# Where the dt products of L2 and A stand, who copies A's five halo tokens, and behind which blocks B's last normalised rows are made

## The chip, the cores and the metric

The kernel runs on the 8 cores of one Trainium2 chip. The time is that of the slowest core, in device microseconds (us). A core has TensorE (PE; PEld is its weight load), VectorE (DVE), ScalarE (ACT), GpSimd (POOL) and SyncE (SP), each with its own stream of instructions, which meet at semaphores. There is no exchange between cores: each computes half a prompt and 16 short sequences.

## The reference

One layer: an input projection, a gated mixer and a state-space mixer (SSD), an output projection, then a convolutional FFN. What the change touches is the input of the first part:

```python
h = rms_norm(x, p["norm_mix_pre"])
proj = h @ p["w_in"]            # [u | v | z | x,B,C | dt]
xbc, new_conv = causal_depthwise_conv(xbc, conv_state, conv_w, conv_b)   # 4 taps
dt = jax.nn.softplus(dt_raw + dt_bias)
a = -jnp.exp(a_log)
da_cs = jnp.cumsum(dt * a)      # inside chunks of 128 tokens
```

`dt * a` is the decay of the state. The convolution needs the three tokens ahead of a piece, so each piece carries a few tokens of the piece before it, its halo.

## The kernel before

A core has 1024 tokens ahead of its own (L1 and L2, 512 each, of which only the SSD state is wanted), then its own: A (510 tokens and a halo) and B (514 tokens, and 128 of the short sequences). The stages follow each other in every engine's program: n1, L1, L2, then for A and again for B x (the x, B, C columns), z, s (SSD), g (gate) and w (output projection), then up, and down twice. An engine may run one stage ahead of the others.

**x units.** L1 and L2 have 20 x units each, A and B 24. A unit is 128 columns of `w_in`: 16 or 32 matmuls into PSUM (L499; two units to a block of weights), two passes of ScalarE (L1260, L1265, into `cacc` and `caccb`), two taps of VectorE (L1777), an addition on GpSimd (L2440) and a silu on ScalarE (L1298). In L1 and L2 a transposition follows (L555), a copy of it by VectorE scaled by dt (L1807, event `evT`, into `xdl`), and a product with B (L571, L574), the state, which ScalarE copies out (L1317 in L1, L1322 and L1323 in L2, event `Stl`). These run two and three units late, so the last ones (`pe_lite_tail`: transpositions 18 and 19, states 17 to 19) stand behind the first three units of the next stage. The state product of a unit waits for `Stl` of the unit before it, since both use one bank.

**dt.** `pe_dt` makes dt of all tokens: 64 matmuls of 32 columns (80 for B, L448), into bank 5. Transpositions 5 to 17 of L1 and L2 use bank 5 too, hence its wait for `evT` of unit 17. VectorE adds the bias (`dve_dtr`, L1743), ScalarE makes the softplus, VectorE multiplies by a (`dve_da`, L1750, L1752, event `da`), and TensorE sums `da` up behind unit 2 (`pe_decay`).

**Normalisation ahead.** `h` of a stage is made during the stages ahead: L2's (tile `hL`) during L1, A's (`hA`) during L2, B's (`hB`) during A's w stage, in two pieces of 256 tokens and 16 rows (L1732, event `hT`), B also in a third of 128. `hA` begins with five tokens that are L2's last; `h7` is the last 128 tokens of L2, which the v products of A read.

**Order.** It is written out by hand. During A's w stage a table says behind which of the 16 output blocks (L1001) VectorE makes which rows of `hB`, as block: (piece, first row, end):

```python
NOUT = {3: (2, 0, 8), 4: (2, 8, 16), 8: (0, 0, 4), 9: (0, 4, 8), 10: (0, 8, 12), 11: (0, 12, 16),
        12: (1, 0, 4), 13: (1, 4, 8), 14: (1, 8, 12), 15: (1, 12, 16)}
```

GpSimd's queue in L2 reads, at units 18 and 19: addition 18, the copies into `hA` and `h7`, a state update, a load of weights, addition 19. SyncE waits for B's `hT` before it loads `sconv`, and for block 15 before it loads A's residual rows (`xr`).

## Time and profile before

| | us |
|---|---|
| median of 3 timed runs | 2503.87 |
| lowest and highest of them | 2446.57, 2804.76 |
| the profiled execution | 2433.96 |
| its span, slowest core (core 5) | 2432.4 |
| spans of the 8 cores | 2420.1 to 2432.4 |
| mean granted TensorE clock of the cores | 0.979 to 0.982 |

The profiled execution is one run of its own, recorded with all instructions; its span goes from the first to the last instruction of a core. Bracketed times in its timeline are what an engine stood idle just before, with the instruction that ended it. The granted clock is 1.00 at 2.4 GHz and 0.50 at 1.2 GHz. Rows are of core 5 unless said otherwise.

### The profile page before, as it was taken

To read this page: it belongs to the slowest core of one execution; us is meant where nothing else is said; L and a number is where in the kernel's file an instruction comes from. 1 tells how busy PE (TensorE), PEld (TensorE's weight loads), DVE (VectorE), ACT (ScalarE), POOL (GpSimd) and SP (SyncE) were. 2 spreads that over 40 slices of the span, in tenths; PEclk is the share of its full clock that TensorE was granted. 3 is DMA by queue.
4 is the path that set the end of the run, shared out by engine and by line. 5 is a ranking of instruction groups with operands and counts; after the bars stand their busy time and mean duration, and the time that the engine had idled before them with its cause. 6 is when DMAs were issued, how large, how long until landed. Compare 5 with 4: busy or idle time off the path is not lost.

```text
span 2432.4 us, 44549 instructions; the slowest of 8 cores (2420.1 to 2432.4 us)
## 1 busy us (share of the span) xinstructions
PE 2267.8 (93%) x15841; PEld 1461.0 (60%) x15841; DVE 1335.6 (55%) x2711; ACT 881.4 (36%) x1622; POOL 672.9 (28%) x753
## 2 busy tenths in 40 slices
PE   5888999988999899888999999999999999999995
PEld 4467887557446565556676445555555676446763
DVE  4668433675335834774421796888888985000113
ACT  3666543652226644652211442333333332111111
POOL 0336632560002833651100320222221310110223
PEclk8999999999999999999999999999999999999998
DMA  8776787665986976856597999566655986987996
GB/s 195 148 167 116 122 160 134 103 147 161 187 161 128 204 144 111 131 156 213 118 187 150 193 185 189 136 165 164 147 135 136 198 169 128 179 152 126 175 191 184
DMA packets 83337, 382.58 MB, mean 157 GB/s; under 512 B 9648, under 2 KB 18224, under 8 KB 57904
## 3 DMA queue, kind: packets, MB, share of 16 engines
q0 software_dynamic: 43952, 283.27, 63.8%
q1 hardware_dynamic: 34560, 79.68, 11.1%
q10 hardware_dynamic: 4608, 16.78, 1.7%
q8 instruction: 131, 2.15, 0.4%
q14 instruction: 86, 0.70, 0.1%
HBM read 576.35 MB, written 61.42 MB: 262 GB/s over the span
## 4 chain that ended last, share of the span: by engine, by line
PE 72%; DVE 9%; DMA 6%; issue 5%; ACT 4%; POOL 2%; DVEq 0%; SPq 0%; ACTq 0%; POOLq 0%
PE psum L1060 24%; PE psum L1001 10%; PE psum L1083 10%; PE psum L499 6%; PE psum L701 5%; PE psum L640 5%; PE psum L879 4%; DMA t_x1r<-x_A 2%; DMA t_wslot<-w_down 1%; DMA x_B<-t_mo 1%; DVE t_caccb L1777 1%; PE psum L1103 1%; DVE t_fa L2253 1%; DMA t_wslot<-w_in 1%; DVE t_hL L1732 1%
## 5 line engine op out<-in xcount | busy, mean ns | idle before, releaser
L1060 PE MATMUL psum<-t_h,t_wslot 128*128 128x324 bf16 (+2 forms) x4224 | 698.7, 327 | 4.7 <-DVE t_fa L2264 3.9
L1060 PEld LDWEIGHTS psum<-t_h,t_wslot 128*128 128x128 bf16 x4224 | 410.4, 97 | 292.5 <-issue 9.7
L1083 PE MATMUL psum<-t_actT,t_wslot 128*128 128x321 bf16 (+1 forms) x1936 | 323.9, 329 | 7.8 <-DMA t_wslot<-w_down 6.1
L1618 ACT ACTIVATE t_fa<-psum,t_cpk 128x510 f32<-128x510 f32 (+2 forms) x264 | 175.9, 671 | 425.0 <-PE psum L1060 312.8
L1083 PEld LDWEIGHTS psum<-t_actT,t_wslot 128*128 128x128 bf16 x1936 | 188.5, 97 | 143.6 <-issue 12.1
L1001 PE MATMUL psum<-t_mix,t_wslot 128*128 128x321 bf16 (+1 forms) x1536 | 255.8, 329 | 1.8 <-issue 1.8
L1001 PEld LDWEIGHTS psum<-t_mix,t_wslot 128*128 128x128 bf16 x1536 | 150.6, 98 | 105.3 <-issue 4.3
L2320 DVE TENSOR_TENSOR t_accf<-t_accf,t_sqf 128x510 f32<-128x510 f32 (+2 forms) x32 | 23.8, 744 | 322.8 <-ACT t_sqf L1646 322.8
L2253 DVE SCALAR_TENSOR_TENSOR t_fa<-psum,t_cpk,t_fa 128x510 f32<-128x510 f32 (+2 forms) x264 | 150.3, 569 | 78.7 <-ACT t_fa L1618 77.7
L2440 POOL TENSOR_TENSOR t_cacc<-t_cacc,t_caccb 128x512 f32<-128x512 f32 (+2 forms) x88 | 117.1, 1331 | 213.2 <-DVE t_caccb L1777 123.3
L2264 DVE SCALAR_TENSOR_TENSOR t_fa<-psum,t_cpk,t_fa 128x510 f32<-128x510 f32 (+2 forms) x264 | 150.3, 569 | 18.3
L2430 POOL DMA_DIRECT2D t_wslot<-w_up x62 | 34.8, 561 | 442.6 <-PE psum L1060 396.6
L1642 ACT COPY t_fo<-psum 128x321 f32<-128x321 f32 (+1 forms) x48 | 23.0, 480 | 317.1 <-PE psum L1083 290.4
L499 PE MATMUL psum<-t_hL,t_wslot 128*128 128x258 bf16 (+2 forms) x896 | 133.5, 306 | 0.0
L1777 DVE SCALAR_TENSOR_TENSOR t_cacc<-psum,t_cpk,t_cacc 128x512 f32<-128x512 f32 (+2 forms) x88 | 65.7, 747 | 113.1 <-ACT t_caccb L1265 62.1
L499 PE MATMUL psum<-t_hB,t_wslot 128*128 128x322 bf16 (+1 forms) x768 | 109.5, 302 | 8.8 <-DVE t_caccb L1777 8.8
L2430 POOL DMA_DIRECT2D t_wslot<-w_down x64 | 34.1, 533 | 278.9 <-PE psum L1083 233.6
L1260 ACT ACTIVATE t_cacc<-psum,t_cpk 128x512 f32<-128x512 f32 (+2 forms) x88 | 70.7, 804 | 110.1 <-PE psum L499 100.9
L499 PEld LDWEIGHTS psum<-t_hL,t_wslot 128*128 128x128 bf16 x896 | 86.6, 99 | 35.4 <-issue 0.6
L499 PEld LDWEIGHTS psum<-t_hB,t_wslot 128*128 128x128 bf16 x768 | 74.2, 98 | 44.3 <-issue 13.9
L2183 DVE TENSOR_TENSOR t_accw<-t_accw,t_sqw 128x512 f32<-128x512 f32 (+1 forms) x30 | 22.8, 759 | 123.2 <-ACT t_sqw L1567 123.1
L499 PE MATMUL psum<-t_hA,t_wslot 128*128 128x259 bf16 (+1 forms) x768 | 88.0, 276 | 1.3 <-DVE t_caccb L1777 1.3
(314 smaller groups left out, 3553.4 us busy)
## 6 DMA issues: line engine op xcount, KB each, us to landing
t_wslot<-w_up POOLq DMA_DIRECT2D x62, 1024.0 KB, 10.5
t_wslot<-w_in POOLq DMA_DIRECT2D x60, 1024.0 KB, 10.2
t_wslot<-w_down POOLq DMA_DIRECT2D x64, 704.0 KB, 8.8
t_wslot<-w_out POOLq DMA_DIRECT2D x32, 1024.0 KB, 12.0
t_wslot<-w_v POOLq DMA_DIRECT2D x16, 1024.0 KB, 9.9
t_wslot<-w_ub POOLq DMA_DIRECT2D x16, 1024.0 KB, 7.1
t_sj<-sstT POOLq DMA_DIRECT2D x32, 512.0 KB, 10.8
o_sst_s<-t_sj ACTq DMA_DIRECT2D x32, 512.0 KB, 6.6
```

The source lines that it names most:

```text
L499: o = pe.matmul(psf[:, r0:r0 + n], W[:, (half * 16 + k) * 128:(half * 16 + k + 1) * 128], H[g][:, k, c0:c0 + n], start=(k == 0), stop=(k = ...
L640: o = pe.matmul(bk[:, 0:n], W[:, kk * 128:(kk + 1) * 128], H[g][:, k, c0:c0 + n], start=(k == 0), stop=(k == 15))
L701: o = pe.matmul(bk, h[:, k, c0:c0 + 128], W[:, (k % 8) * 512:(k % 8 + 1) * 512], start=(k == 0), stop=(k == 15))
L879: o = pe.matmul(bk[:, 0:n], W[:, kk * 128:(kk + 1) * 128], H[g][:, k, c0:c0 + n], start=(k == 0), stop=(k == 15))
L1001: o = pe.matmul(bk[:, 0:n], W[:, k * 128:(k + 1) * 128], mix[g][:, k, c0:c0 + n], start=(i == 0), stop=(i == 31))
L1060: o = pe.matmul(bk[:, 0:n], W[:, kk * 128:(kk + 1) * 128], h[:, k, c0:c0 + n], start=(k == 0), stop=(k == 15))
L1083: o = pe.matmul(bk[ck][:, 0:n], W[:, k * 128:(k + 1) * 128], actT[g][:, kk, c0:c0 + n], start=(kk == 0), stop=(kk == 43))
L1618: a.activation(fa[q][z][:, o0:o0 + w], pb("fconv", g, c, z, ck)[:, 2:2 + w], AF.Identity, bias=fcw[:, ch, 3:4], scale=fcw[:, ch, 2:3]).the ...
L1777: o = v.scalar_tensor_tensor(out, src, w(3 - d), out, MUL, ADD)
L2253: v.scalar_tensor_tensor(out, bk[:, 1:1 + npr], w(1), out, MUL, ADD).then_inc(dq.h, dq.ev())
L2264: o = v.scalar_tensor_tensor(out, bk[:, 0:npr], w(0), out, MUL, ADD)
L2440: pl.tensor_tensor(cacc[u % 3][:, o:npr], cacc[u % 3][:, o:npr], caccb[g][u % 2][:, o:npr], ADD).then_inc(po.h, po.ev("conv", g, c))
```

## The change

- In L2 and A the dt products stand behind the first x unit and the tail of the stage before, no longer ahead of them. The first x unit now waits for the normalised input itself. On VectorE `dve_dtr` stands behind the taps of unit 0, and `dve_da` behind those of unit 1. L1 and B keep their order.
- The five halo tokens of `hA` are copied by VectorE at unit 3 of L2, no longer by GpSimd at unit 18. `h7` stays on GpSimd; A's s stage waits for it, no longer A's x stage.
- The last 16 rows of `hB` are made as 6, 5 and 5 behind blocks 12 to 14, no longer as 4 behind each of 12 to 15.

```diff
--- before.py
+++ after.py
@@ -577,7 +577,10 @@
     BEHIND = {"L2": "L1", "A": "L2"}
 
     def pe_lite(pe, g):
-        pe_dt(pe, g)
+        if g == "L1":
+            pe_dt(pe, g)
+        else:
+            pe.wait_ge(dq.h, dq.of("hT", g, 1))
         for u in range(20):
             if g == "L1" and u < 4:
                 if u >= 2:
@@ -592,6 +595,8 @@
                     pe_wdone()
             if g in BEHIND and u < 3:
                 pe_lite_tail(pe, BEHIND[g], u)
+                if u == 0:
+                    pe_dt(pe, g)
             if u == 2:
                 pe_decay(pe, g)
             for p in range(2):
@@ -610,8 +615,10 @@
 
     def pe_xmain(pe, g):
         if g == "A":
-            pe.wait_ge(po.h, po.of("hA"))
-        pe_dt(pe, g)
+            pe.wait_ge(dq.h, dq.of("hA"))
+            pe.wait_ge(dq.h, dq.of("hT", g, 1))
+        else:
+            pe_dt(pe, g)
         for u in range(24):
             if u % 2 == 0:
                 W = pe_w(pe)
@@ -620,6 +627,8 @@
                 pe_wdone()
             if g in BEHIND and u < 3:
                 pe_lite_tail(pe, BEHIND[g], u)
+                if u == 0:
+                    pe_dt(pe, g)
             if u == 2:
                 pe_decay(pe, g)
             if u == 4:
@@ -708,6 +717,7 @@
         pe.wait_ge(de.h, de.of("z", g, 14, 1))
         if g == "A":
             pe.wait_ge(aq.h, aq.of("etot", g))
+            pe.wait_ge(po.h, po.of("h7"))
         else:
             pe.wait_ge(aq.h, aq.of("rs", "x", "A"))
             pe.wait_ge(aq.h, aq.of("Ejx"))
@@ -1167,7 +1177,7 @@
     NADD = {0: [(2, 1)], 1: [(2, 2), (2, 3)], 4: [(0, 1)], 5: [(0, 2)], 6: [(0, 3)], 9: [(1, 1), (1, 2)], 10: [(1, 3)]}
     NRS = {3: 2, 8: 0, 12: 1}
     NOUT = {3: (2, 0, 8), 4: (2, 8, 16), 8: (0, 0, 4), 9: (0, 4, 8), 10: (0, 8, 12), 11: (0, 12, 16),
-            12: (1, 0, 4), 13: (1, 4, 8), 14: (1, 8, 12), 15: (1, 12, 16)}
+            12: (1, 0, 6), 13: (1, 6, 11), 14: (1, 11, 16)}
 
     def act_nsq(a, g, p, k):
 
@@ -1810,13 +1820,19 @@
 
     def dve_lite(v, g):
         nxt = {"L1": "L2", "L2": "A"}[g]
-        dve_dtr(v, g)
+        if g == "L1":
+            dve_dtr(v, g)
         for u in range(20):
             if g in BEHIND and u < 2:
                 dve_evT(v, BEHIND[g], 18 + u)
             dve_taps(v, g, u)
-            if u == 0:
+            if g == "L2" and u == 0:
+                dve_dtr(v, g)
+            if u == (1 if g == "L2" else 0):
                 dve_da(v, g)
+            if g == "L2" and u == 3:
+                v.wait_ge(dq.h, dq.of("hT", "L2", 1))
+                v.tensor_copy(hA[:, :, 0:5], hL[:, :, 1019:1024]).then_inc(dq.h, dq.ev("hA"))
             if u == 4:
                 v.wait_ge(aq.h, aq.of("etot", g))
                 v.tensor_tensor(flat(sm[g], 2, 4), flat(sm[g], 2, 4), flat(sm[g], 0, 4), MUL).then_inc(dq.h, dq.ev())
@@ -1857,12 +1873,15 @@
     CST_U = 5
 
     def dve_xmain(v, g):
-        dve_dtr(v, g)
+        if g == "B":
+            dve_dtr(v, g)
         for u in range(24):
             if g in BEHIND and u < 2:
                 dve_evT(v, BEHIND[g], 18 + u)
             dve_taps(v, g, u)
-            if u == 0:
+            if g == "A" and u == 0:
+                dve_dtr(v, g)
+            if u == (1 if g == "A" else 0):
                 dve_da(v, g)
             if CST_U <= u < CST_U + 10 and (u - CST_U) % 2 == 0:
                 dve_csT(v, g, (u - CST_U) // 2)
@@ -2460,8 +2479,7 @@
             pool_conv(pl, g, u)
             if g == "L2" and u == 18:
                 pl.wait_ge(dq.h, dq.of("hT", "L2", 1))
-                pl.tensor_copy(hA[:, :, 0:5], hL[:, :, 1019:1024]).then_inc(po.h, po.ev())
-                pl.tensor_copy(h7[:, :, :], hL[:, :, 896:1024]).then_inc(po.h, po.ev("hA"))
+                pl.tensor_copy(h7[:, :, :], hL[:, :, 896:1024]).then_inc(po.h, po.ev("h7"))
             if g == "L2" and u >= 8:
                 pool_St7(pl, u - 8)
             if g == "L2" and u == 4:
```

On TensorE, from L2's last state product into A's second x unit. Before:

```order
L574 MATMUL psum<-t_xdl,t_BtL 128x128
L448 MATMUL psum<-t_wdt,t_hA 128x32 [waits stage_end_act,stage_end_dve,stage_end_pool,pool_step,dve_step,dve_evac]
L448 MATMUL psum<-t_wdt,t_hA 128x32 x63
L499 MATMUL psum<-t_hA,t_wslot 128x259 [waits w_loaded0,dve_evac]
L499 MATMUL psum<-t_hA,t_wslot 128x259 x15
L499 MATMUL psum<-t_hA,t_wslot 128x258 x16
L555 MATMUL psum<-t_identb,t_xsl 128x128 [waits act_step,dve_evac]
L555 MATMUL psum<-t_identb,t_xsl 128x128 x3
L571 MATMUL psum<-t_xdl,t_BtL 128x128 [waits dve_evac,act_step]
L571 MATMUL psum<-t_xdl,t_BtL 128x128 x2
L574 MATMUL psum<-t_xdl,t_BtL 128x128
L499 MATMUL psum<-t_hA,t_wslot 128x259 [waits dve_evac]
```

Now:

```order
L574 MATMUL psum<-t_xdl,t_BtL 128x128
L499 MATMUL psum<-t_hA,t_wslot 128x259 [waits stage_end_act,stage_end_dve,stage_end_pool,dve_step,w_loaded0,dve_evac]
L499 MATMUL psum<-t_hA,t_wslot 128x259 x15
L499 MATMUL psum<-t_hA,t_wslot 128x258 x16
L555 MATMUL psum<-t_identb,t_xsl 128x128 [waits act_step,dve_evac]
L555 MATMUL psum<-t_identb,t_xsl 128x128 x3
L571 MATMUL psum<-t_xdl,t_BtL 128x128 [waits dve_evac,act_step]
L571 MATMUL psum<-t_xdl,t_BtL 128x128 x2
L574 MATMUL psum<-t_xdl,t_BtL 128x128
L448 MATMUL psum<-t_wdt,t_hA 128x32 [waits dve_step,dve_evac]
L448 MATMUL psum<-t_wdt,t_hA 128x32 x63
L499 MATMUL psum<-t_hA,t_wslot 128x259 [waits dve_evac]
```

The dt products and the first unit with its tail have changed places; the wait for `pool_step` is gone, and that for VectorE's `evT` (in `dve_evac`) stays with dt. L2's start has the same exchange.

On VectorE, the rows of B's normalisation (L1732, now L1742) between the running sums of blocks 12 to 15 (L2183, now L2202), and the first instructions of B's x stage. Before:

```order
L2183 TENSOR_TENSOR t_accw<-t_accw,t_sqw 128x512 [waits act_evac,dve_step]
L1732 SCALAR_TENSOR_TENSOR t_hB<-t_xst,t_cpk,t_nrs 128x256 [waits act_step]
L1732 SCALAR_TENSOR_TENSOR t_hB<-t_xst,t_cpk,t_nrs 128x256 x3
L2183 TENSOR_TENSOR t_accw<-t_accw,t_sqw 128x512 [waits act_evac,dve_step]
L1732 SCALAR_TENSOR_TENSOR t_hB<-t_xst,t_cpk,t_nrs 128x256 x4
L2183 TENSOR_TENSOR t_accw<-t_accw,t_sqw 128x512 [waits act_evac,dve_step]
L1732 SCALAR_TENSOR_TENSOR t_hB<-t_xst,t_cpk,t_nrs 128x256 x4
L2183 TENSOR_TENSOR t_accw<-t_accw,t_sqw 128x512 [waits act_evac,dve_step]
L1732 SCALAR_TENSOR_TENSOR t_hB<-t_xst,t_cpk,t_nrs 128x256 x4
L1743 TENSOR_TENSOR t_dtr<-psum,t_cpk 128x160 [waits stage_end_pe,stage_end_act,stage_end_pool,small_mm_done]
```

Now:

```order
L2202 TENSOR_TENSOR t_accw<-t_accw,t_sqw 128x512 [waits act_evac,dve_step]
L1742 SCALAR_TENSOR_TENSOR t_hB<-t_xst,t_cpk,t_nrs 128x256 [waits act_step]
L1742 SCALAR_TENSOR_TENSOR t_hB<-t_xst,t_cpk,t_nrs 128x256 x5
L2202 TENSOR_TENSOR t_accw<-t_accw,t_sqw 128x512 [waits act_evac,dve_step]
L1742 SCALAR_TENSOR_TENSOR t_hB<-t_xst,t_cpk,t_nrs 128x256 x5
L2202 TENSOR_TENSOR t_accw<-t_accw,t_sqw 128x512 [waits act_evac,dve_step]
L1742 SCALAR_TENSOR_TENSOR t_hB<-t_xst,t_cpk,t_nrs 128x256 x5
L2202 TENSOR_TENSOR t_accw<-t_accw,t_sqw 128x512 [waits act_evac,dve_step]
L1753 TENSOR_TENSOR t_dtr<-psum,t_cpk 128x160 [waits stage_end_pe,stage_end_act,stage_end_pool,small_mm_done]
```

Nothing stands behind the sum of block 15 any more but B's first own instruction.

## Rows read from the trace of the kernel before

**Rows 1.** The page, parts 1 and 5: busy us (share) xinstructions; group | busy, mean ns.

```profile
PE 2267.8 (93%) x15841; PEld 1461.0 (60%) x15841; DVE 1335.6 (55%) x2711; ACT 881.4 (36%) x1622; POOL 672.9 (28%) x753
...
L1777 DVE SCALAR_TENSOR_TENSOR t_cacc<-psum,t_cpk,t_cacc 128x512 f32<-128x512 f32 (+2 forms) x88 | 65.7, 747 | 113.1 <-ACT t_caccb L1265 62.1
```

**Rows 2.** Timeline, core 5, start of L2: start us, us, engine, line, [idle before].

```profile
138.36 2.35 DVE L1732 SCALAR_TENSOR_TENSOR t_hL<-t_xst,t_cpk,t_nrs 128x256 bf16<-128x256 f32 x4
...
141.95 0.67 DVE L1807 TENSOR_TENSOR t_xdl<-psum,t_sm 128x512 bf16<-128x512 bf16 x1
...
142.77 1.82 PE L448 MATMUL psum<-t_wdt,t_hL 128*128 128x32 bf16 x64 [3.70 <-DVEq L360]
...
144.12 0.25 ACT L1317 COPY t_St<-psum 128x128 f32<-128x128 f32 x1
...
144.43 4.88 PE L499 MATMUL psum<-t_hL,t_wslot 128*128 128x258 bf16 x32
...
149.59 3.71 PE L499 MATMUL psum<-t_hL,t_wslot 128*128 128x258 bf16 x32
...
153.14 0.39 PE L555 MATMUL psum<-t_identb,t_xsl 128*128 128x128 bf16 x4
```

**Rows 3.** Busy time by stretches, core 5: engines, PEclk, DMA.

```profile
245.40:250.80 5.40, 5.40 (x39) 4.00 (x36) 0.29 (x1) 0.95 (x3) 4.14 (x9) 0.64 0.76 126
...
741.10:751.40 10.30, 10.30 (x72) 6.88 (x69) 2.45 (x6) 3.09 (x10) 0.00 (x0) 0.85 0.79 212
```

**Rows 4.** Timeline, core 5, start of A's x stage.

```profile
240.73 0.28 POOL L2463 COPY t_hA<-t_hL 128x80 bf16<-128x80 bf16 x1
240.92 1.89 POOL L2464 COPY t_h<-t_hL 128x2048 bf16<-128x2048 bf16 x1
...
242.87 0.68 DVE L1807 TENSOR_TENSOR t_xdl<-psum,t_sm 128x512 bf16<-128x512 bf16 x1
...
243.69 1.88 PE L448 MATMUL psum<-t_wdt,t_hA 128*128 128x32 bf16 x64 [2.88 <-POOL t_Sb L2451]
...
245.25 1.28 POOL L2440 TENSOR_TENSOR t_cacc<-t_cacc,t_caccb 128x512 f32<-128x512 f32 x1
...
245.41 5.58 PE L499 MATMUL psum<-t_hA,t_wslot 128*128 128x259 bf16 x32
...
247.35 0.27 ACT L1323 COPY t_Q<-psum 128x128 f32<-128x128 f32 x1
...
251.27 3.71 PE L499 MATMUL psum<-t_hA,t_wslot 128*128 128x259 bf16 x32
```

**Rows 5.** Timeline, core 5, end of block 15, start of B's x stage.

```profile
707.28 27.95 PE L1001 MATMUL psum<-t_mix,t_wslot 128*128 128x512 bf16 x128
...
730.24 1.67 DVE L1732 SCALAR_TENSOR_TENSOR t_hB<-t_xst,t_cpk,t_nrs 128x256 bf16<-128x256 f32 x4
...
739.00 2.30 PE L448 MATMUL psum<-t_wdt,t_hB 128*128 128x32 bf16 x80 [3.77 <-DVEq L360]
...
751.40 1.02 PE L1039 MATMUL psum<-t_accw,t_c 128*128 128x512 f32 x2
...
782.76 17.71 PE L499 MATMUL psum<-t_hB,t_wslot 128*128 128x322 bf16 x128 [0.77 <-DVE t_caccb L1777]
```

**Rows 6.** Timeline, TensorE, L1 stage: first core 4, then core 5.

```profile
78.61 1.97 PE L429 MATMUL psum<-t_nq,t_c 128*128 128x256 f32 x8 [2.03 <-ACT t_xsl L1298]
...
81.22 2.98 PE L429 MATMUL psum<-t_nq,t_c 128*128 128x256 f32 x8 [2.03 <-ACT t_xsl L1298]
```

**Rows 7.** Timeline, VectorE, core 5, in L2 and in A's x stage.

```profile
153.84 1.27 DVE L1752 TENSOR_TENSOR t_sm<-t_sm,t_arep 128x128 f32<-128x128 f32 x1
...
169.24 1.23 DVE L1721 TENSOR_TENSOR t_nq<-t_nq 128x1024 f32<-128x1024 f32 x1 [3.12 <-ACT t_nq L1186]
...
255.75 0.34 DVE L1752 TENSOR_TENSOR t_sm<-t_sm,t_arep 128x128 f32<-128x128 f32 x1
```

**Rows 8.** DMA issues, 690 to 800 us: KB each, median us to landing.

```profile
t_sconv<-sconvT SPq DMA_DIRECT2D x1, 576.0 KB, 9.1
```

## Prediction

> **What bounds the kernel now.** I read four views, in this order. The page's busy table first: TensorE is busy for 93% of the span and no other engine for more than 60%, so a change gains only where TensorE stands still or runs at its lower clock [rows 1]. Then, with the diff beside it, the timeline around the three places it touches: the starts of L2, of A's x stage and of B's x stage. The reader is to see in each the idle time in brackets on the dt products (L448) and who ends it. At L2 TensorE stands 3.70 us [rows 2], at A 2.88 us [rows 4], at B 3.77 us [rows 5]. Then the busy table by stretches, for the granted clock: the x units behind these pauses ran at a mean clock of 0.64 (A) and 0.85 (B) instead of 1.00 [rows 3]. Last, two single rows for what pauses do to the clock [rows 6] and what VectorE and GpSimd do to each other [rows 7], and one landing [rows 8]. At most 10.35 us of pause and some 4.5 us of lower clock stand at these places, 0.6% of the span.
>
> **L2's start.** Before, TensorE waits for the copy behind transposition 17 of L1 (VectorE L1807, 141.95 + 0.67 = 142.62), since dt writes the bank from which that copy reads. The x unit now goes first and needs only L2's second normalised piece, which ends at 138.36 + 2.35 = 140.71; the order of the banks asks for L1's units 16 and 17, read long before. From a releaser's end to TensorE's start I take the 0.15 us of this place (142.62 to 142.77). So unit 0 starts at 140.86, 1.91 us earlier than dt did. Then each step at full clock: 3.55 us to the next transposition (149.59 to 153.14), 0.45 for the tail of L1, and 1.66 for dt (142.77 to 144.43). Unit 1 starts at 146.5 instead of 149.59: 3.1 us, of which 1.9 are pause and 1.2 the lower clock of unit 0, which took 4.88 [rows 2]. The tail's state product wants ScalarE's copy of the state before it, done at 144.37 [rows 2]; TensorE comes to it at 144.6, so it just passes.
> Whether 1.8 us of remaining pause still lowers the clock isn't shown here: two cores each had a pause of 2.03 us at the same instruction, and one ran the next eight products in 1.97 us, the other in 2.98 [rows 6]. If it falls, up to 1.9 us are lost on the units behind (A's unit 0 took 5.58 instead of 3.71 [rows 4]). I take full clock, since 1.8 is below 2.03, and keep 1.2 as the lower end.
>
> **A's start.** The change takes away the wait for GpSimd's copies (240.92 + 1.89 = 242.81), but they weren't last: L1807 ended at 242.87 + 0.68 = 243.55 and TensorE started at 243.69 [rows 4]. With the x unit first both go, and unit 0 starts straight behind L2's last state product, at 240.8. It ends at 244.3, and the transposition behind it finds its input, L2's silu of unit 18, written long before. The next instruction is the state product of L2's unit 17. It waits for ScalarE's copies of the state product before it (L1322, L1323), which ScalarE has queued behind the silu of unit 19, which waits for GpSimd's addition of unit 19 (L2440, 245.25), which GpSimd has queued behind the same 1.89 us copy of h7, a state update and a weight load. Of that chain the change removes only the copy of five tokens, 0.19 us from its start to the next one's. So the last of ScalarE's copies ends at 247.35 + 0.27 - 0.19 = 247.43 and TensorE goes on at 247.6: it stands 2.9 us again, now behind unit 0 instead of ahead of it. Before, this row was no wait, because TensorE came to it only at the end of unit 0, 0.2 us ahead of 251.27.
> Behind the pause come 0.2 us of state product, 1.72 of dt (243.69 to 245.41) and unit 1. If the clock falls as it did, unit 1 takes the 5.4 us that unit 0 took (245.41 to 251.27, less the tail's 0.45), and unit 2 starts at 247.6 + 0.2 + 1.7 + 5.4 + 0.45 = 255.35, against 255.27 before (251.27 + 3.55 + 0.45): minus 0.1 us. If it stays up, 1.8 us are won. The pause is as long as the one that lowered it, so I take -0.1, with 1.8 as the upper and -0.5 as the lower end.
>
> **The later `da`.** dtr and da move behind the first and second taps; decay behind unit 2 needs them. ScalarE's softplus (a table load and four operations, with dtr ahead of them some 2.9 us, an estimate) runs beside unit 1's 3.55. From the end of unit 1: ScalarE's two passes and then VectorE's two taps, 0.75 us each and 1.45 a pair [rows 1], first operation of da 0.3, second 0.34 [rows 7], so 3.6 us, while TensorE has 0.45 + 3.55 + 0.3 = 4.3: no wait. But GpSimd's addition starts at the end of the same taps, and beside it the second operation took 1.27 us instead of 0.34 [rows 7]: then 4.5 us against 4.3, a wait of 0.2 at each of the two places. I take 0.2 at each. The Trainium skill (SBUF — State Buffer, section Who interferes with whom) says that a VectorE instruction with two SBUF inputs and a GpSimd instruction that reads SBUF exclude each other for a whole instruction, whichever starts first. By that rule the collision is certain where da follows the taps; by the quick row it would cost nothing and the sum be 0.4 us better.
>
> **The five tokens on VectorE.** One copy more at L2's unit 3. An L1732 pass over 256 columns took 1.67 / 4 = 0.42 us, and the copy is smaller; VectorE stood 3.12 us just there [rows 7]. Nothing; without that cover 0.4 us. v products wait for h7 much later: nothing.
>
> **B's start.** The last 16 rows of B's normalisation go as 6, 5 and 5 behind blocks 12 to 14 instead of four times 4. One row is 0.42 us. Behind block 14 the first four began at 730.24; five end at 732.3, while TensorE ends block 15 at 707.28 + 27.95 = 735.23 [rows 5]. The margin is 2.9 us. A block takes 7.0 us (27.95 / 4), and VectorE has one sum and four rows in it, so one or two more rows (0.42 and 0.83 us) delay nothing. dt then starts at once, at 735.2, instead of at 739.00: 3.8 us. dt is 2.14 (739.00 to 741.14). Two units behind it took until 751.40, so 10.26; at full clock four take 17.71, two 8.86 [rows 5]. The chain mean comes at 735.2 + 2.14 + 8.86 = 746.2 instead of 751.40: 5.2 us. If dt's narrow products alone let the clock fall, only 3.8 remain; L1's, at full clock between wide units, had no such effect that I could see, so I take 5.2 less 0.1. The SyncE queue releases its sconv load with the normalisation, so some 6 us earlier, and the residual loads with TensorE's block 15, so 3.5 us earlier; weights for the first eight units are already issued. Landing took 9.1 us [rows 8], so sconv is there at 741.6, before ScalarE wants it behind unit 0 and its first passes, at 741.7 + 1.5.
>
> **Sum.** L2 3.1 - 0.2, A -0.1 - 0.2, B 5.1: 7.7 us. All behind it is issued relative to TensorE and moves along. Against the profiled execution's 2433.96: **2426 us**. The ends are 1.0 - 0.7 + 3.8 = 4.1 and 3.1 + 1.8 + 5.2 = 10.1, so 2424 to 2430. The three timed runs lie higher, 2446.57 at the least and 2503.87 in the median; less the same sum they would be 2439 and 2496.
>
> **Rivals.**
> 1. *A's pause goes altogether* (the change does all it aims at): GpSimd's addition 19 is early enough. Then unit 1 of A starts at 240.8 + 3.55 + 0.45 + 1.72 = 246.5, 4.8 us earlier, and the sum is 12.5: 2421. Against it stands the chain of rows above; it needs 3 us of slack that no row has. 7%.
> 2. *The pauses move, here and elsewhere, and the clock stays low*: at L2 the shorter pause lowers it as before, and at B dt's 80 narrow products do. 1.0 - 0.7 + 3.8, or less where VectorE's order holds B up: 0 to 4 us, around 2432. For it: rows 6 show that 2 us can do. 17%.
> 3. *Slower: the residual loop of B's x stage.* SyncE loads a row into one of four slots, GpSimd adds it in order ahead of its next convolution, and TensorE waits for the taps behind. Started earlier, its loads meet other weight traffic. It decides when a landing takes longer than four units, 4 x 4.43 = 17.7 us; each microsecond over it is paid by 12 later rows in groups of four, so 6 us over cost 18, less 7.7 won: 2444. Against it: a landing of 9.1 us at this place [rows 8]. 4%.
> 4. *The change does something else*, a run to run shift over 10 us included: 4%.
> Forecast (4 to 10 us won): 68%.
>
> **How the numbers follow.** A measurement of this kernel can tell some 2% from no change, and the sum is 0.3%. The range takes in rivals 1 and 2 and the median of the timed runs less the sum, since I can't tell by which of them the time will be given: 2417 to 2498; the forecast's own range on the profile is 2424 to 2430. Faster by over 2%: 3%. Within: 94%. Slower: 3%.
>
> **What would show it.** L2: pause ahead of the first x unit 1.8 us, and clock 1.00 behind it. A: no pause ahead of the first L499, one of 2.9 us ahead of L571, released by ScalarE's copies; a mean clock well under 1 in unit 1. Decay products (L458 to L468) with an idle of 0.1 to 0.4. B: dt within 0.2 us of block 15, units at 4.43. I am wrong if A's L571 has no pause, or if the clock behind B's dt is below 1.

## The result, and the profile after

| | before | after |
|---|---|---|
| timed executions | 9 | 9 |
| median, us | 2503.87 | 2437.18 |
| lowest and highest | 2441.38, 2808.27 | 2435.2, 2796.99 |
| the profiled execution | 2433.96 | 2436.25 |

The ratio is **0.9966**, with a 95% interval of 0.9953 to 0.998: the change wins 0.34%, about 8 us. Executions in which the cores of one die ran over 1% longer at a lower clock, or that took over 1.5% longer than the kernel's fastest, are left out of this and every ratio below; in the kernel before these are five of nine, which is why its median says little; the other four lie from 2441.38 to 2446.9. The profiled execution of the changed kernel is slower than that of the kernel before, though the pauses at the three places became shorter in sum.

First the cores of the changed kernel: span and mean granted clock.

```profile
core 0: 2411.6 us, clock 0.986
...
core 3: 2434.7 us, clock 0.982
```

One program, the same sizes of data, and 23 us between two cores of one execution; the time is the slowest of eight such spans.

TensorE and VectorE at L2's start, core 5 (start us, us, engine, line; idle before it in brackets). It answers to [rows 2]; L1732 is now L1742.

```profile
136.09 2.35 DVE L1742 SCALAR_TENSOR_TENSOR t_hL<-t_xst,t_cpk,t_nrs 128x256 bf16<-128x256 f32 x4
...
138.91 3.71 PE L499 MATMUL psum<-t_hL,t_wslot 128*128 128x258 bf16 x32 [2.10 <-DVE t_hL L1742]
...
142.90 1.75 PE L448 MATMUL psum<-t_wdt,t_hL 128*128 128x32 bf16 x64
...
144.50 3.71 PE L499 MATMUL psum<-t_hL,t_wslot 128*128 128x258 bf16 x32
...
151.60 1.95 PE L499 MATMUL psum<-t_hL,t_wslot 128*128 128x257 bf16 x16 [1.18 <-issue]
152.49 1.27 POOL L2459 TENSOR_TENSOR t_cacc<-t_cacc,t_caccb 128x512 f32<-128x512 f32 x1 [11.32 <-issue]
```

The pause is 2.10 us, on all eight cores within 0.01, and unit 0 runs at full clock. From the start of VectorE's last rows to unit 1 it takes 8.41 us (136.09 to 144.50), before 11.23 (138.36 to 149.59 in [rows 2]): 2.8 won. The last two rows were not forecast: a stop of 1.18 us in the middle of unit 2, where the code has no wait, and GpSimd's first addition 6.9 us behind the taps that release it (they end at 145.58; over the eight cores 2.5 to 8.6 us, in the kernel before 0.1 to 2.4).

A's start, TensorE, core 5, to be held against [rows 4]:

```profile
237.98 0.22 PE L574 MATMUL psum<-t_xdl,t_BtL 128*128 128x128 bf16 x1
239.35 3.71 PE L499 MATMUL psum<-t_hA,t_wslot 128*128 128x259 bf16 x32 [1.15 <-issue]
242.89 0.39 PE L555 MATMUL psum<-t_identb,t_xsl 128*128 128x128 bf16 x4
244.97 0.33 PE L571 MATMUL psum<-t_xdl,t_BtL 128*128 128x128 bf16 x3 [1.69 <-ACT t_Q L1333]
...
245.20 1.75 PE L448 MATMUL psum<-t_wdt,t_hA 128*128 128x32 bf16 x64
246.80 3.71 PE L499 MATMUL psum<-t_hA,t_wslot 128*128 128x259 bf16 x32
```

The one pause of 2.9 us became two, 1.15 and 1.69 (1.00 and 1.84 on six cores), and the unit behind them takes 3.71 us, where the unit behind the old pause took 5.58.

B's start, core 5, against [rows 5]:

```profile
724.65 2.06 DVE L1742 SCALAR_TENSOR_TENSOR t_hB<-t_xst,t_cpk,t_nrs 128x256 bf16<-128x256 f32 x5
...
730.25 2.15 PE L448 MATMUL psum<-t_wdt,t_hB 128*128 128x32 bf16 x80 [0.61 <-issue]
732.25 8.94 PE L499 MATMUL psum<-t_hB,t_wslot 128*128 128x322 bf16 x64
```

0.61 us instead of 3.77, and two units in 8.94, full clock.

A's seventh unit and GpSimd ahead of it, core 1, a place that the prediction didn't look at:

```profile
257.99 5.44 POOL L2515 TENSOR_SCALAR t_St<-t_St,t_cpk 128x2048 f32<-128x2048 f32 x1 [0.19 <-POOL t_St L2473]
263.39 0.60 POOL L2449 DMA_DIRECT2D t_wslot<-w_in  x1
264.01 2.51 POOL L2459 TENSOR_TENSOR t_cacc<-t_cacc,t_caccb 128x514 f32<-128x514 f32 x2
```
```profile
269.05 15.11 PE L499 MATMUL psum<-t_hA,t_wslot 128*128 128x259 bf16 x135 [2.29 <-DVE t_caccb L1787]
```

GpSimd multiplies the whole state by a flag in one instruction of 5.44 us, and two additions stand behind it. They hold ScalarE's silus, those ScalarE's passes of unit 5, those VectorE's taps, and TensorE needs the bank that the taps read.

To see where gains stay, I cut each core's timeline at five points. Medians over the eight cores, us: *L2* from the last product ahead of it to its own last product; *A* from there to its third x unit; *mid* from there to the end of block 15; *B* from there to the end of its second x unit; *to there* the sum from the span's start.

| profiled execution | L2 | A | mid | B | to there |
|---|---|---|---|---|---|
| before | 101.9 | 14.25 | 480.0 | 16.4 | 749.4 |
| before_again | 102.0 | 14.24 | 480.9 | 16.5 | 750.5 |
| after | 100.5 | 12.58 | 482.8 | 11.5 | 741.7 |
| after_again | 100.8 | 12.58 | 482.6 | 11.5 | 744.1 |

L2 wins 1.3 us, A 1.7, B 4.9: 7.9 us. *mid*, where no instruction of the change stands, looks 2 to 3 us longer, but here the median misleads: in *mid* the cores fall into groups (in `after` one stands at 476.7, two at 479, five at 483), and the median jumps from one group to the next. The mean of *mid* over the 24 cores of `before`, `before_again` and `b_rows` (an experiment below) is 481.0 us, over those of `after`, `after_again` and `no_b_rows` 481.6: a difference of 0.5 ± 0.7 before rounding. `da_first` and `nt12`, with the same instructions there as the changed kernel, have medians of 479.9. So the runs don't show that the change loses anything in *mid*. By means over the cores of the four rows above, L2 wins 1.0 ± 0.5, A 1.3 ± 0.2 and B 4.9.

### The profile page after: what moved, and what is told of

It reads as the page before. It is cut to its first block, busy times and chain, and to the rows that moved or that the text cites. A ratio compares the mean times of both kernels' runs of the same rounds, so it can differ in the third digit from the quotient of the medians.

```text
span 2434.7 us, 44553 instructions; the slowest of 8 cores (2411.6 to 2434.7 us)
## 1 busy us (share of the span) xinstructions
PE 2262.5 (93%) x15841; PEld 1456.2 (60%) x15841; DVE 1330.6 (55%) x2712; ACT 881.2 (36%) x1622; POOL 672.2 (28%) x752
## 4 chain that ended last, share of the span: by engine, by line
PE 72%; DVE 9%; DMA 6%; issue 5%; ACT 4%; POOL 2%; SPq 1%; DVEq 0%; ACTq 0%; POOLq 0%
PE psum L1070 23%; PE psum L1093 11%; PE psum L1011 10%; PE psum L710 6%; PE psum L499 6%; PE psum L649 5%; PE psum L889 4%; DMA t_wslot<-w_down 2%; DMA t_x1r<-x_A 1%; DMA t_xst<-xl 1%; DMA x_B<-t_mo 1%; DVE t_caccb L1787 1%; PE psum L1113 1%; DVE t_fa L2272 1%; DMA cvx<-t_wv 1%
## 5 line engine op out<-in xcount | busy, mean ns | idle before, releaser
L1093 PEld LDWEIGHTS psum<-t_actT,t_wslot 128*128 128x128 bf16 x1936 | 188.4, 98 | 143.7 <-issue 12.6
L2202 DVE TENSOR_TENSOR t_accw<-t_accw,t_sqw 128x512 f32<-128x512 f32 (+1 forms) x30 | 22.8, 759 | 124.0 <-ACT t_sqw L1577 123.9
```

Of the source, the lines that this page charges most:

```text
L1093: o = pe.matmul(bk[ck][:, 0:n], W[:, k * 128:(k + 1) * 128], actT[g][:, kk, c0:c0 + n], start=(kk == 0), stop=(kk == 43))
```

## The experiments

Each ran beside the kernel before on the same chip; kernels with the same figure under "before" shared its runs. The two medians are over all executions, the ratio and the last column over the compared ones. Since the slowest of eight cores is a noisy number, the last column gives the mean over the cores' spans, in us, minus the same for the kernel before, with its standard error.

| kernel | median | before | ratio, 95% interval | mean over cores |
|---|---|---|---|---|
| b_rows | 2430.74 | 2440.17 | 0.9969 [0.9946, 0.9992] | -7.4 ± 1.1 |
| no_b_rows | 2438.67 | 2440.17 | 0.9984 [0.9952, 1.0015] | -2.4 ± 1.0 |
| h7_late | 2434.74 | 2440.17 | 0.997 [0.9949, 0.999] | -7.6 ± 0.9 |
| late_load | 2432.35 | 2440.17 | 0.9979 [0.9956, 1.0003] | -7.0 ± 1.5 |
| after_again | 2436.88 | 2447.18 | 0.996 [0.9945, 0.9974] | -9.5 ± 1.5 |
| no_drain | 2445.45 | 2447.18 | 0.9966 [0.9945, 0.9986] | -6.0 ± 1.2 |
| nt12 | 2450.41 | 2447.18 | 1.0014 [0.9997, 1.0031] | -0.5 ± 1.4 |
| best1 | 2444.63 | 2447.18 | 0.9981 [0.9961, 1.0001] | -2.0 ± 0.9 |
| before_again | 2440.8 | 2446.37 | 0.9997 [0.9975, 1.0019] | -0.7 ± 1.2 |
| da_first | 2431.48 | 2446.37 | 0.9944 [0.9921, 0.9967] | -9.9 ± 1.4 |
| best2 | 2432.9 | 2446.37 | 0.9968 [0.9952, 0.9983] | -9.0 ± 1.1 |
| best3 | 2438.09 | 2446.37 | 0.9972 [0.9956, 0.9989] | -7.7 ± 0.9 |
| stf_split | 2425.74 | 2442.79 | 0.9937 [0.9911, 0.9963] | -11.4 ± 1.5 |
| best4_again | 2453.7 | 2439.51 | 0.9949 [0.9918, 0.998] | -12.0 ± 1.2 |
| best5 | 2428.03 | 2439.51 | 0.9951 [0.9927, 0.9975] | -11.3 ± 0.7 |
| before_stf | 2440.01 | 2439.51 | 0.9992 [0.9968, 1.0016] | +1.3 ± 1.0 |

Unless said otherwise a kernel is the changed one with the edit shown.

**The parts apart.** `b_rows` is the kernel before with the new table, `no_b_rows` the changed kernel with the old one.

> The kernel before with the new table for B's last rows alone (6, 5, 5 behind blocks 12 to 14). Theory (the three parts are worth what the traces of before and after show locally: B 4.7 us, of which 3.2 pause and 1.5 clock): dt starts within 0.7 us of block 15, two units behind it take 8.9 us at clock 1.00, L2 and A stay as before (pauses of 3.7 and 2.9 us ahead of dt); time 4.7 us under before, ratio 0.998. Rival (B's earlier start is given back later, by the residual loop or the loads behind it): the same local rows, but a ratio of 1.000 and the next stages start no earlier than in the kernel before. Rival 2 (the measured 8 us of the change come from L2 and A alone): the same ratio of 1.000 with no local gain.

> The changed kernel with B's rows as before (four times four), so L2's and A's parts alone. Theory: L2's unit 1 starts some 3 us and A's unit 2 some 1.8 us earlier relative to what stands ahead of them, minus up to 2 us of new pauses within L2; sum 3 us, ratio 0.9988, and B's dt again stands 3.8 us. Rival (L2's gain is eaten within L2 by GpSimd's late first addition): the end of L2 is as early as before within 0.5 us on the median core, and the ratio is 0.9995 or more.

In `b_rows` dt stands behind a pause of 0.58 us on all eight cores and *B* falls from 16.4 to 11.5; L2 and A are as before (pauses of 3.70 and 2.88). In `no_b_rows` *B* is 16.5, *L2* 101.4, *A* 12.6 and *mid* 483.0. B's part is -7.4 ± 1.1 in the mean over cores, the other two -2.4 ± 1.0: B carries most of the change, and the other two agree with the 2.2 us by which their stretches are shorter. Together they are 9.8, as much as the changed kernel's own 9.5 ± 1.5. That B's part is 2.5 us more than its stretch shows, some two standard errors, no run explains.

**A's second pause.**

```diff
-            if g == "L2" and u == 18:
+            if g == "A" and u == 0:      # behind pool_St7 of A's first unit
                 pl.wait_ge(dq.h, dq.of("hT", "L2", 1))
                 pl.tensor_copy(h7[:, :, :], hL[:, :, 896:1024]).then_inc(po.h, po.ev("h7"))
```

> The changed kernel with GpSimd's copy of h7 moved behind its first convolution and state update of A's x stage. Theory (the pause ahead of L571 behind A's unit 0 is the 1.89 us of this copy ahead of addition 19): that pause, 1.84 us, falls to under 0.3, unit 1 starts 1.6 us or more earlier, time 1.8 us under the changed kernel, nothing waits for h7. Rival (the pause is ScalarE's own chain, or the copy now delays GpSimd's addition 1 and with it ScalarE's silu of unit 1 and the transposition): the pause stays at 1 us or more, or a new one of 1 to 2 us shows behind unit 1 or 2.

TensorE of `h7_late`, core 5:

```profile
239.02 3.71 PE L499 MATMUL psum<-t_hA,t_wslot 128*128 128x259 bf16 x32 [1.00 <-issue]
242.57 0.39 PE L555 MATMUL psum<-t_identb,t_xsl 128*128 128x128 bf16 x4
242.96 0.33 PE L571 MATMUL psum<-t_xdl,t_BtL 128*128 128x128 bf16 x3
```
```profile
272.14 2.11 PE L499 MATMUL psum<-t_hA,t_wslot 128*128 128x259 bf16 x9 [3.38 <-DVE t_caccb L1787]
```

The pause ahead of L571 is gone on all eight cores and *A* is 10.75 everywhere: the theory on that pause holds. But the wait at A's seventh unit is 3.4 to 3.7 us on all eight. In the kernel before its median is 1.64 (24 cores of `before`, `before_again` and `b_rows`; from 1.27 to 2.86), in the changed one 1.90 (24 cores of `after`, `after_again` and `no_b_rows`; from none to 2.94). The change itself didn't lengthen this wait by anything clear of its scatter (its means are 1.78 and 1.86), but when 1.8 us more are won ahead of it, 1.5 come back there. The mean of *mid* is 485.2, 3.7 ± 0.9 above the changed kernel's, so more is lost than the wait, and the time shows no gain over the changed kernel (-7.6 ± 0.9). Neither side of the expectation had placed it.

**L2's unforeseen stop.**

```diff
             for p in range(2):
                 s.wait_ge(dq.h, dq.of("hT", b, p))
+                if (g, p) == ("A", 1):
+                    s.wait_ge(po.h, po.of("conv", "L2", ORD["L2"][2]))
```

> The changed kernel with SyncE's 2 MB load of A's second piece held until GpSimd's addition of L2's third unit, some 20 us later. Theory (GpSimd's first addition of L2 and TensorE's stop within unit 2 stand behind that burst, as the fetch of their next instructions does not get through): GpSimd's addition 0 starts within 1 us of the end of VectorE's taps 0 (145.6) on all cores instead of 0.4 to 9 us behind, TensorE's stop of 0.6 to 1.2 us on the three cores goes, and so does the wait for ScalarE's copy at 156; up to 1.5 us won. Rival (the late restart has nothing to do with the load): additions start as late and as scattered as before, 146 to 155, with the DMA share low there. Rival 2: the later load arrives too late for ScalarE's squares of unit 7 and costs some us.

With the 2 MB load issued at 159.27 instead of 138.51 no core has a stop inside unit 2 (three of eight had in each of `after` and `after_again`, of 0.4 to 1.2 us), and *L2* is 99.6. GpSimd's addition 0 is 1.7 to 4.4 us behind its taps instead of 2.5 to 8.6, not under 1. One run of eight cores would not settle it (`stf_split` below has the early load and no stop either). Taken together, the eight kernels here with L2's new order and the early load have such a stop of 0.3 us or more on 16 of 64 cores, the seven with the late load (`late_load` and the later combinations) on none of 56. So the load's burst is the cause of the stops and of about half the late restart (5.3 us in the mean, 2.9 without it); what holds GpSimd for the rest stays open. That the fetch of instructions is what waits is an inference: nothing in the records shows a fetch beside its instruction.
With GpSimd earlier, a wait of 0.46 us ahead of the decay products stands on six cores, 0.53 and 0.90 on the others: the collision that the prediction priced at 0.2. At A it stands on three cores and costs more, 1.1 to 1.2 us. `late_load`, core 1:

```profile
152.62 1.26 POOL L2459 TENSOR_TENSOR t_cacc<-t_cacc,t_caccb 128x512 f32<-128x512 f32 x1 [0.54 <-DVE t_caccb L1787]
152.77 1.26 DVE L1762 TENSOR_TENSOR t_sm<-t_sm,t_arep 128x128 f32<-128x128 f32 x1
...
154.17 0.46 PE L458 MATMUL psum<-t_sm,t_cpk 128*128 128x128 f32 x2 [0.46 <-DVE t_sm L1762]
```

**The stop at a stage's end.** At a stage's end TensorE's program has a `drain`, and then tells the other engines that the stage is done. Here the `drain` and that signal are dropped; who waited for them waits for the counts of TensorE's last products.

```diff
-            stage_end(pe, "pe")
+            pe_end[n] = (mm.n, sx.n)
```

> The changed kernel without TensorE's drain at the end of each stage; who waited for the end of a stage of TensorE now waits for the counts of its last products. Theory (the 1.0 us ahead of A's unit 0 and the 0.6 us ahead of B's dt are this drain and what stands behind it): 0.15 us or less is left at both, 0.15 instead of 0.47 from the end of VectorE's last row to L2's unit 0, and some 0.4 to 0.9 us are won at each boundary at which TensorE waits for nothing else: 3 to 6 us in all, ratio to the changed kernel 0.998 to 0.999. Rival (the pause is the load of the next stage's instructions or the branch): it stays at 1.0 and 0.6 us, nothing is won.

TensorE of `no_drain`, core 5 (ten lines further down in the file), A and then B:

```profile
235.56 3.70 PE L509 MATMUL psum<-t_hA,t_wslot 128*128 128x259 bf16 x32 [0.48 <-issue]
...
241.84 0.33 PE L581 MATMUL psum<-t_xdl,t_BtL 128*128 128x128 bf16 x3 [2.35 <-ACT t_Q L1343]
```
```profile
725.79 2.15 PE L458 MATMUL psum<-t_wdt,t_hB 128*128 128x32 bf16 x80
```

B's 0.6 us are the drain: none is left, and *B* is 10.8. At A half goes, 1.00 to 0.48, and the next pause grows by the same, 1.84 to 2.35. And that one longer pause lowers the clock: on six of eight cores unit 1 runs slower than 3.71 us, here on core 7, and *A* is 13.5 instead of 12.6.

```profile
246.29 0.33 PE L581 MATMUL psum<-t_xdl,t_BtL 128*128 128x128 bf16 x3 [2.35 <-ACT t_Q L1343]
...
248.12 5.36 PE L509 MATMUL psum<-t_hA,t_wslot 128*128 128x259 bf16 x32
```

L2's pause stays 2.1: there VectorE's rows end last. In the sum nothing is won (-6.0 ± 1.2 against -9.5 ± 1.5).

**L2's pause, and a first combination.**

```diff
-    NT = {"L1": ((3, 7), (8, 13)), "L2": ((1, 6), (7, 12))}
+    NT = {"L1": ((3, 7), (8, 12)), "L2": ((1, 6), (7, 12))}
```

> The changed kernel with the mean of L2's second normalised piece one unit earlier in L1 (behind unit 12 instead of 13), so that VectorE's 16 rows go behind units 14 to 17 instead of 15 to 18. Theory (the 2.1 us ahead of L2's unit 0 are rows that VectorE, busy without a gap from unit 15 on, does one after the other; it had idle time of 1.75 and 2.51 us in units 13 and 14): the pause falls to under 0.7 us, won 1.5 us. Rival (TensorE or ScalarE waits for the squares or the sums that the mean needs, one unit earlier): a pause of about as much behind unit 12, ended by VectorE or ScalarE, and nothing won.

`nt12`, core 5:

```profile
107.62 1.21 DVE L1731 TENSOR_TENSOR t_nq<-t_nq 128x1024 f32<-128x1024 f32 x1
109.09 3.75 PE L429 MATMUL psum<-t_nq,t_c 128*128 128x256 f32 x8 [4.90 <-DVE t_nq L1731]
```

The rival came out: L2's pause falls to 0.9, but 4.90 us stand behind unit 12, where TensorE waits for VectorE's last sum of squares, and the mean itself runs at half clock (3.75 against 1.89 in the changed kernel). `best1` has this edit, `h7_late`'s, `late_load`'s and `no_drain`'s.

> The changed kernel with four edits together: h7 copied in A's x stage, SyncE's load of A's second piece held until L2's third unit, the mean of L2's second piece one unit earlier, no drain of TensorE at stage ends. Theory (the four gains add up, as they lie at different places): 1.8 + 1 + 1.5 + 4 = 8 us under the changed kernel, ratio to before 0.993. Rival (the pauses move on: with L2 and A starting earlier, GpSimd's first addition or ScalarE's chain is late instead): L2's and A's own pauses go, but new ones of about 2 us stand behind unit 2 or 4; ratio to before 0.995 or more.

The ratio of 0.9981 is the rival's, for another reason: its cores come to L2 5 us later, by nt12's pause. Behind it its stretches are the shortest so far but *mid* (98.5, 10.75, 485.5, 10.8).

**The base.** The same two kernels again.

> The changed kernel once more, unchanged. Theory (one profiled execution is no base for a sum of some us: the spans of the cores change from run to run by about 10 us with the work unchanged): the local rows repeat (L2's pause 2.1, A's 1.0 and 1.8, B's 0.6 and 8.9 for two units), while the slowest core is another one and its time differs by 3 us or more from the 2436.25 of the first profile; ratio to before 0.9966 again within 0.001. Rival (the change is worth less than its local rows, 8 us, because something late in the kernel gives it back in a fixed way): the profiled time repeats within 1 us, and the stages behind B's start are each longer than in the kernel before on all cores.

> The kernel before once more, unchanged. Theory (the 2433.96 us on which the prediction was set was a low draw: a span is the slowest of eight cores, and behind B's start alone the same program takes 1673 to 1683 us from core to core): pauses and units repeat at L2, A and B, but the profiled time is another one, 2436 to 2448, and the mean over cores of the span ahead of B's third unit repeats within 1.5 us of 749.5. Rival (the profiled execution of a kernel repeats, and the changed kernel's 2436.25 was the odd one): 2434 again within 1 us; ratio to before 1.000 in both.

Spans of `before_again`:

```profile
core 3: 2438.8 us, clock 0.979
...
core 5: 2420.4 us, clock 0.982
```

In the kernel before core 5 was the slowest with 2432.4; here it is the fastest with 2420.4. Pauses, units and the stretches repeat; the profiled times don't: 2433.96 and 2440.34 before, 2436.25 and 2434.11 after. Two profiles of the same program differ by 6.4 us, almost the whole sum.

**The collision.**

```diff
+            if g == "L2" and u == 1:     # A likewise
+                dve_da(v, g)
             dve_taps(v, g, u)
             if g == "L2" and u == 0:
                 dve_dtr(v, g)
-            if u == (1 if g == "L2" else 0):
-                dve_da(v, g)
```

> The changed kernel with da ahead of the second taps instead of behind them, in L2 and in A. Theory (the waits of 0.46 us ahead of L2's decay products and of 0.5 to 1.1 ahead of A's, on the cores whose GpSimd addition 1 starts with the end of the taps, are da's second operation at 1.27 instead of 0.29 us beside that addition): da runs alone, 0.35 and 0.29, and no core waits ahead of the decay products; won up to 0.5 us in L2 and 0 to 1 in A, too little for the ratio, which stays within 0.001 of the changed kernel's. Rival (da waits for ScalarE's softplus, and holds up the second taps behind it): taps 1 start later and TensorE waits for them ahead of unit 3.

`da_first`, core 1:

```profile
149.07 0.29 DVE L1762 TENSOR_TENSOR t_sm<-t_sm,t_arep 128x128 f32<-128x128 f32 x1
...
151.16 1.26 POOL L2463 TENSOR_TENSOR t_cacc<-t_cacc,t_caccb 128x512 f32<-128x512 f32 x1 [1.85 <-DVE t_caccb L1787]
151.69 0.44 PE L458 MATMUL psum<-t_sm,t_cpk 128*128 128x128 f32 x2
```

No core waits ahead of the decay products, in L2 or in A. (On one core da now met addition 0 instead, at 1.18 us, without a wait.) In the sum it can't be told from the changed kernel: -9.9 ± 1.4. `best2` is `h7_late`, `late_load`, `da_first` and `no_drain` together; `best3` is `best2` with the drains.

> The changed kernel with four edits: h7 copied in A's x stage, SyncE's load of A's second piece held until L2's third unit, da ahead of the second taps, no drain of TensorE at stage ends. Theory (local gains add, from the medians over cores of the stretches: L2 from 100.8 to 98.5, A's first two units from 12.6 to 10.8, B's from 11.5 to 10.8): the start of B's third unit 4 to 5 us earlier than in the changed kernel, 12 earlier than in the kernel before; ratio to before 0.994 to 0.995. Rival (TensorE's clock takes back what the pauses give: the stretch from A's third unit to B's start was 480.0 us in the kernel before and 482.8 in the changed one): that stretch and the rest each grow by 1 to 3 us, ratio 0.997.

> As best2, with TensorE's drains in their place. Theory: A's pause ahead of unit 0 is 1.0 again and B's 0.6, so 1.5 to 2 us more than best2, nothing else; ratio 0.995. Rival (the drains cost nothing in the sum, since other waits end last at these places): the same time as best2 within 0.5 us.

`best2` has *L2* 100.1, *A* 10.75, *B* 10.8, and a wait of 3.3 to 3.7 us at A's seventh unit on every core; `best3` has *mid* 484.9. In L2, A and B together they win 3 and 2 us over the changed kernel, and neither is faster than it in the mean over cores. About 1.5 of it goes into that wait, which is what the next runs test.

**The product over the state.**

```diff
-            if g == "A" and u == 2:
-                pl.wait_ge(po.h, po.n)
-                pl.tensor_scalar(St[:, :], St[:, :], flg[:, 0:1], None, MUL).then_inc(po.h, po.ev("Stf"))
+            if g == "A" and 8 <= u < 16:
+                d = St[:, 256 * (u - 8):256 * (u - 7)]
+                pl.tensor_scalar(d, d, flg[:, 0:1], None, MUL).then_inc(po.h, po.ev("Stf") if u == 15 else po.ev())
```

> The changed kernel with GpSimd's one product over the whole state (5.44 us behind A's unit 2) cut into eight pieces of 256 columns behind units 8 to 15. Theory (what L2, A and the h7 edit win comes back in part as TensorE's wait for VectorE's taps at A's seventh unit, 1.3 to 1.7 us in the kernel before, 1.8 to 2.3 in the changed one, 3.3 to 3.7 in best2 and best3, because additions 3 and 4 stand behind this product): no wait of over 0.5 us on L499 between 255 and 285 us, the stretch from A's third unit to B's start 2 us shorter, mean over cores of the span 2 us under the changed kernel. Rival (the wait is ScalarE's, by its table loads and decay steps there): a wait of over 1 us stays.

> best2 with the product over the state cut in the same way. Theory: the wait of 3.3 us goes, so that what best2 wins ahead of A's third unit is kept; the stretch behind it falls from 482.5 to some 479.5, mean over cores of the span 2419 or less, ratio to before 0.993 to 0.995. Rival (TensorE's clock takes it back): the wait goes, but the granted clock between 380 and 420 us is lower by as much and the mean over cores stays at 2422.

> best4 once more, since only two of its executions could be compared. Theory: mean over cores of the span 2415 to 2418, B's third unit at 736 us (750 in the kernel before), ratio to before 0.993 to 0.995. Rival (what is won ahead of 400 us is lost behind B's start): B's third unit at 736 again, the mean over cores above 2420.

> best4 with TensorE's drains in their place. Theory: 1 to 2 us more than best4 by its local rows (0.5 at A, 0.75 at B), ratio 0.994 to 0.996; no wait of over 1 us at A's seventh unit. Rival: the same as stf_split (mean over cores 2418), since the earlier L2 and A end in another wait of A.

> The kernel before with the product over the state cut up, and nothing else. Theory (the rebound at A's seventh unit is a property of A that the change only met): its wait of 1.3 to 1.7 us goes here as well, the stretch from A's third unit to B's start falls from 480 to 477 us, mean over cores 3 us under the kernel before; the changed kernel with the same cut, 11.4 us under the kernel before, is then 8 us under this one, which is the sum of the change's local gains. Rival (the wait is of the change's making): no difference to the kernel before.

`stf_split`, core 1, the same place as above:

```profile
261.57 1.28 POOL L2459 TENSOR_TENSOR t_cacc<-t_cacc,t_caccb 128x514 f32<-128x514 f32 x1
262.32 22.89 PE L499 MATMUL psum<-t_hA,t_wslot 128*128 128x259 bf16 x204
265.89 1.27 POOL L2459 TENSOR_TENSOR t_cacc<-t_cacc,t_caccb 128x514 f32<-128x514 f32 x1 [3.04 <-DVE t_caccb L1787]
```

TensorE runs through. The wait is gone on seven of eight cores (core 0 has one of 2.00 at 260), and *mid* is 476.7 instead of 482.7 (means over cores 477.4 and 481.4), more than the 2 us of wait. The rest is the clock at the boundary from z to s: from 380 to 420 us its granted clock is 0.925 in the mean over cores, in `after` 0.871, so 2.2 us of clock less. Busy time by engine from 390 to 410 us; a row ends with granted clock, DMA share and GB/s. `after` core 0, `after` core 1, `stf_split` core 1:

```profile
390.00:410.00 20.00, 17.45 (x146) 13.11 (x146) 7.19 (x16) 9.88 (x19) 3.09 (x4) 0.91 0.76 148
```
```profile
390.00:410.00 20.00, 18.81 (x116) 14.01 (x114) 6.20 (x14) 8.36 (x16) 2.55 (x3) 0.66 0.58 110
```
```profile
390.00:410.00 20.00, 18.49 (x144) 12.61 (x145) 8.90 (x21) 9.44 (x18) 6.87 (x8) 0.91 0.58 109
```

In `after` core 1 loses (0.91 - 0.66) x 20 = 5.0 us more of clock here than core 0 and waits 1.7 us more (2.29 against 0.61), and its *mid* is 6.6 longer (483.3 and 476.7). This is what sets the groups of *mid* apart: from 380 to 420 us the clock of `after` is 0.96 on the core at 476.7, 0.91 on the two at 479 and 0.83 to 0.87 on the five at 483. What decides on which side a core falls wasn't settled, and the cut doesn't decide it: with the cut in place the same clock is 0.882 in `best5` and 0.850 in `best4_again`.
`before_stf` loses its wait too, and *mid* falls by 1.2 to 2.1 us (478.8; in the means from 481.0 to 478.0), yet its mean over cores is +1.3 ± 1.0: the wait was there before the change, and taking it away alone can't be told from nothing. Between it and `stf_split` lie 12.7 ± 1.8 us; I had put 8. By the stretches of the two profiles 7.9 of them are in L2, A and B and 2.1 in *mid*; the other 2.7 are 1.5 standard errors. So the local sum comes out whole with the cut, but it does without it too (9.5 ± 1.5 in `after_again`), and `stf_split` lies 1.9 ± 2.1 us from the changed kernel, which can't be told from nothing. What the cut is worth shows where more is won ahead of the wait: `best5` is `best3` with the cut and 3.6 ± 1.1 us lower, `best4_again` is `best2` with it and 3.0 ± 1.6 lower. `best4` gave too few executions for a ratio; its repeat and `best5` come to 478.8 to 479.1 in *mid* and to the same mean as `stf_split` within their errors. **The lowest ratio is that of the changed kernel with the cut**, 0.9937 of the kernel before; against the changed kernel neither it nor the further edits can be told in the time.

## Why the prediction was right or wrong, point by point

- **The base: wrong, and it alone makes the number wrong.** The step "Against the profiled execution's 2433.96: 2426 us" took one draw of the slowest of eight cores for the kernel's time. It was lower than each of the nine timed executions of that kernel, and its repeat read 2440.34. The four compared ones lie from 2441 to 2447; less the sum of 7.7 that is about 2437, which the prediction wrote down (2439) and didn't choose. Measured: 2437.18. Against the median of 2503.87, 2426 promised 3.1%; the like-for-like ratio is 0.34%, which is 8.3 us of 2444.
- **The sum, 7.7 us: right in size, in part by luck.** *L2* 2.9 forecast, 1.3 measured; *A* -0.3, 1.7; *B* 5.1, 4.9: 7.9. L2's term was 1.6 too large and A's 2.0 too small, and the two errors cancelled.
- **L2: mechanism right, size off.** From the rows' end to TensorE's start the prediction took 0.15 us; it is 0.47 (138.44 to 138.91). Unit 0 at full clock held on all cores of `after` and on 22 of 24 with `after_again` and `no_b_rows`. Missed altogether: the stop in unit 2 and GpSimd's late restart, behind the load that the very same event releases. 1.5 us of the 2.8 are lost within L2; with the load moved *L2* falls from 100.5 to 99.6, so some 0.9 of them are the load's, and about 0.5 is the wait for the decay below.
- **A: the pause right, the clock wrong.** Forecast: none ahead of the first unit, 2.9 ahead of L571 behind ScalarE's copies, and a fallen clock in unit 1. Measured: 1.00 and 1.84, sum 2.84; the second is the 1.89 us copy of h7, as `h7_late` shows. Half of the 1.00 is the drain; the other half stays open. Two shorter pauses, with 3.7 us of products between, left the clock up on seven of eight cores (20 of 24 with `after_again` and `no_b_rows`). That is no rule: in `late_load`, `nt12`, `da_first` and `stf_split`, with the same two pauses, it fell on 14 of 32. The prediction had named this as its upper end, 1.8; it measured 1.7.
- **Decay waits of 0.2: half right.** At L2 they are mostly 0.46 where the collision happens (up to 1.7), at A up to 1.2, and zero where GpSimd is late, so the collision was not certain. The Trainium skill (SBUF — State Buffer, section Who interferes with whom) says that such a pair of operations excludes each other, and the trace agrees: the operation takes 1.26 us beside the addition and 0.29 without it, and moving it ahead of the taps removes the wait.
- **Five tokens on VectorE: nothing**, as forecast; no wait shows there.
- **B: right, but for the drain.** dt stands behind a pause of 0.6 us, not the 0.15 forecast; two units take 8.94; the earlier loads cost nothing in `b_rows`.
- **"All behind it is issued relative to TensorE and moves along": held for this change as far as can be measured, and not as a rule.** The mean over cores fell by 9.5 ± 1.5 us, no less than the local sum, and *mid* grew by 0.5 ± 0.7. But GpSimd's queue at A's third unit doesn't move with TensorE alone: the wait behind it grows to 3.4 us when 1.8 more are won ahead (`h7_late`).
- **Rivals.** The first (A's pause goes) needed one more edit. The second (clock stays low) fell at B and, but for 2 of 24 cores, at L2, and holds for A on 4 of 24. The third (residual loop) didn't show. One that `h7_late` showed for a further gain, given back at the next wait of the same engines and in the clock behind it, wasn't on the list; nor was L2's loss behind the 2 MB load.

## What to carry to other kernels

Add a sum of local gains to the time that will be compared, not to one profiled execution, and where the time is the slowest of several cores, compare means over cores too: here the ratio's interval was some 5 us to either side, the mean's standard error 1. A median over eight cores that stand in two groups can jump by 2 us or more where the mean stays, as *mid* did. When a pause goes, walk TensorE forward to its next wait and ask whether its releaser started earlier as well; a long instruction of a side engine (here 5.44 us) can hand a further gain back until it is cut up. And list what else hangs on the event that you no longer wait for last: here a 2 MB load.

## What the runs showed of the hardware

- TensorE stopped within a run of products with nothing to wait for, 0.3 to 1.2 us on 16 of 64 cores, while a 2 MB load was landing; with the load some 20 us later, on none of 56.
- The same program's span differed by 11 to 31 us between the cores of one profiled execution, and a core that was slowest in one was fastest in the next.
- The drain of TensorE at a stage's end cost 0.6 us where nothing else waited, and 0.5 at another place.
- Pauses of 1.00 and 1.84 us with 3.7 us of products between left the clock at 1.00 on 20 of 24 cores of the changed kernel and lowered it on 14 of 32 cores of four variants of it; without the drain, with 0.48 and 2.35, it was lowered on six of eight.
- A VectorE operation of 0.29 us took 1.26 beside a GpSimd addition that had started 0.15 us earlier (152.62 and 152.77).
